# Turning from projections to attention: V in one step, gate steps first, short streams' sums last, seven banks

## The diff under test

Four things. V's four blocks are one step of the list instead of two (in the last group it stands before U(1)). Seven banks (0 to 6) go round for the projections, and the head sums have bank 7 alone. In the last group the short streams' sums (`u_fin`) begin earlier or later by a step, use four more small buffers, and their last DVE operations are no longer given two steps later but at the turn (`u_last`). At the turn the first three gate steps of branch A come before any attention unit, in banks of the projections; the pooling maps of the last group stand between them; and the guard on all engines is replaced, buffer by buffer, by the resources that share its memory (`al_tg`, `al_yt`, `al_PT`, `al_mT`); some buffers change places for that.

```diff
+    al_mT = [rX[NG - 1], r_ub[1], r_ub[1] + r_SS, r_SS + r_ub[0], r_ub[0] + r_ktm + r_vtm]
+    al_tg, al_yt = r_sq[0:2], r_sq[2:4]
+    al_PT = [[r_sq[3]] + r_sl, [r_sl[2]] + r_rst]
...
-    DB = list(range(6))
+    DB = list(range(7))
...
-        sb_ = 6 + cnt["st"] % 2
-        cnt["st"] += 1
+        sb_ = 7
...
-        s_, rs_ = pool_adds(usT, cg, 96, Su[k], Su[k + 1], r_us, r_Su[k], r_Su[k + 1])
+        sb, rsb = (Su, r_Su) if cg < 2 else (Sx, r_Sx)
+        s_, rs_ = pool_adds(usT, cg, 96, sb[k], sb[k + 1], r_us, rsb[k], rsb[k + 1], x3g)
...
-        chain(None, [(2, fin)])
+        u_last[cg] = fin
...
         if g < NG - 1:
-            seq = [K, Vv(0, 1), U(3), Q(0), Vv(2, 3), Q(1), U(2), Q(2, 3), Q(3), U(1), Q(4, 2), Q(5), U(0), Q(6, 1), Q(7, 0)]
+            seq = [K, Vv(0, 1, 2, 3), U(3), Q(0), Q(1), U(2), Q(2, 3), Q(3), U(1), Q(4, 2), Q(5), U(0), Q(6, 1), Q(7, 0)]
         else:
-            seq = [U(3), K, U(2), Vv(0, 1), U(1), Q(0, 3), U(0), Vv(2, 3), Q(1, 2, 3), Q(2, 1, 2), Q(3, 0, 1), Q(4, None, 0), Q(5), Q(6), Q(7)]
+            seq = [U(3), K, U(2), Vv(0, 1, 2, 3), U(1), Q(0), U(0), Q(1, None, 3), Q(2, 3, 2), Q(3, 2, 1), Q(4, 1, 0), Q(5, 0), Q(6), Q(7)]
...
-    for c in (3, 2, 1, 0):
-        step_ya(NG - 1, c)
-    flush_later()
...
-    for b in range(8):
-        run_pend(b)
-    p2guard = P.guard()
-    mtguard = p2guard + out_dmas
...
+    turn = [[], [(3, 4), (2, 1)], [(1, 4), (0, 3)]]
+    lead = [(0, 1), (2, 3), (7, 5)]
     while ai < 40 or units or u1 or u2:
-        u0 = units.pop(0)() if units else None
+        u0 = None
+        c, g = ai // NG, ai % NG
+        gb, pbn = lead[ai] if ai < len(lead) else (6, 7)
+        if ai >= len(lead):
+            u0 = units.pop(0)() if units else None
         if ai < 40:
-            a_gate(ai // NG, ai % NG)
+            a_gate(c, g, gb)
+        if ai == 0:
+            next_step()
+        if ai < 40:
+            a_tanh(c, g, gb)
         if u2:
             unit_tr(u2)
         if u1:
             unit_pv(u1)
         if ai < 40:
-            a_proj(ai // NG, ai % NG)
-            if ai % NG == NG - 1:
-                release(BA + ai // NG)
+            a_proj(c, g, pbn)
+            if ai == 0:
+                next_step()
...
+                for b in range(8):
+                    run_pend(b)
+            if ai == 0:
+                for x in (3, 2, 1, 0):
+                    u_last[x]()
+            a_mul(c, g, pbn)
+            if ai < len(turn):
+                for (yc, bk) in turn[ai]:
+                    step_ya(NG - 1, yc, bk)
+            if g == NG - 1:
+                release(BA + c)
             ai += 1
         u1, u2 = u0, u1
```

More of the change, by code:

```diff
@@ L230, in build @@
     m0 = cur
-    e = scr
+    tg, e = at("tg", [128, GW], F32, scr)
+    yt, e = at("yt", [128, 4, 128], BF16, e)
     PT = []
@@ L235, in build @@
         PT.append(t)
-    yt, e = at("yt", [128, 4, 128], BF16, e)
-    tg, e = at("tg", [128, GW], F32, e)
     assert e <= m0
@@ L265, in build @@
     e = mt_off
[L266 to L269, removed]
+    ub = [None, None]
+    ub[1], e = at("ub1", [128, 4, 16 + GW], F32, e)
     SS = []
@@ L273, in build @@
         SS.append(t)
+    ub[0], e = at("ub0", [128, 4, 16 + GW], F32, e)
     ktm, vtm = [], []
@@ L287, in build @@
     vfs, e = at("vfs", [64, 128], F32, e)
+    Sx = []
+    for i in range(4):
+        t, e = at("Sx%d" % i, [128, 96], F32, e)
+        Sx.append(t)
     assert e <= x4
@@ L333, in build @@
     r_SS = [R("S%d" % i) for i in range(4)]
+    r_Sx = [R("Sx%d" % i) for i in range(4)]
     r_Su = [R("Su%d" % i) for i in range(4)]
     r_PT = [R("PT0"), R("PT1")]
+    al_mT = [rX[NG - 1], r_ub[1], r_ub[1] + r_SS, r_SS + r_ub[0], r_ub[0] + r_ktm + r_vtm]
+    al_tg, al_yt = r_sq[0:2], r_sq[2:4]
+    al_PT = [[r_sq[3]] + r_sl, [r_sl[2]] + r_rst]
     r_yt, r_tg, r_hb = R("yt"), R("tg"), R("hbg")
@@ L345, in build @@
     out_dmas = []
-    cnt = {"sq": 0, "sl": 0, "rst": 0, "bk": 0, "st": 0, "S": 0, "tb": 0}
+    cnt = {"sq": 3, "sl": 0, "rst": 0, "bk": 0, "st": 0, "S": 0, "tb": 0}
     def run_pend(b):
@@ L740, in step_v, with pool_adds @@
                         in_=vt[64 * c2:64 * c2 + 64, 0:ni, 64 * h:64 * h + 64]), r=[rvt], w=[r_V[g][c2][p][h]])
-    def pool_adds(src, cg, L, s0, s1, rs, r0, r1):
+    def pool_adds(src, cg, L, s0, s1, rs, r0, r1, al=[]):
         P.gps(lambda: G.tensor_tensor(out=s0[:, 1:L], in0=src[:, cg, 1:L], in1=src[:, cg, 0:L - 1], op=ALU.add), r=[rs], w=[r0],
-              extra=mguard)
+              extra=mguard + al)
         if cg >= 1:
-            P.gps(lambda: G.tensor_tensor(out=s1[:, 3:L], in0=s0[:, 3:L], in1=s0[:, 1:L - 2], op=ALU.add), r=[r0], w=[r1])
+            P.gps(lambda: G.tensor_tensor(out=s1[:, 3:L], in0=s0[:, 3:L], in1=s0[:, 1:L - 2], op=ALU.add), r=[r0], w=[r1], extra=al)
         if cg >= 2:
@@ L753, in build @@
     ya_f = []
+    u_last = {}
+    x3g = []
     def step_u(g, cg):
@@ L808, in fin, with step_ya @@
                     r=[rs_, r_us], w=[r_ya[NG - 1][cg]])
-        chain(None, [(2, fin)])
-    def step_ya(g, cg):
+        u_last[cg] = fin
+    def step_ya(g, cg, bk=None):
         n = MN[g]
         m0_ = MC0[g] - HALO
-        bk = nb(DB)
+        bk = nb(DB) if bk is None else bk
         P.pe(lambda: T.matmul(ps[:, bk, 0:n], lhsT=Wpw[:, cg, :], rhs=ya[:, cg, m0_:m0_ + n], start=True, stop=True),
@@ L853, in build @@
     need_h("n2", 0)
+    cnt["bk"] = 5
     mguard = P.guard()
@@ L858, in build @@
             samp_setup()
+            x3g.extend([P.last["dve"], P.last["act"], r_xsp[3].w])
         def K():
@@ L901, in build @@
                   r=r_K[NG - 1][0] + r_K[NG - 1][1], w=[r_kn])
-    for b in range(8):
-        run_pend(b)
-    p2guard = P.guard()
-    mtguard = p2guard + out_dmas
+    assert cnt["bk"] % 7 == 0 and cnt["sq"] % 4 == 0, (cnt["bk"] % 7, cnt["sq"] % 4)
     ucnt = {"k": 0}
@@ L923, in unit_scores @@
                 P.act(lambda: S.activation(out=pt[:, a:z, :], in_=ps[:, a:z, :], func=AF.Exp, scale=0.125,
-                                           bias=cv_[:, col:col + 1]), r=[bank[x] for x in range(a, z)] + [r_c], w=[rpt], extra=p2guard)
+                                           bias=cv_[:, col:col + 1]), r=[bank[x] for x in range(a, z)] + [r_c], w=[rpt] + al_PT[k])
         return ("m", pc, pt, rpt)
@@ L943, in samp_scores @@
         P.act(lambda: S.activation(out=pt[:, 0, :], in_=ps[:, 0, :], func=AF.Exp, scale=0.125, bias=cv_[:, C_ZERO:C_ZERO + 1]),
-              r=[bank[0], r_c], w=[rpt])
+              r=[bank[0], r_c], w=[rpt] + al_PT[k])
         P.act(lambda: S.activation(out=pt[0:64, 1, 0:256], in_=ps[0:64, 1, 0:256], func=AF.Exp, scale=0.125,
-                                   bias=cv_[0:64, C_ZERO:C_ZERO + 1]), r=[bank[1], r_c], w=[rpt])
+                                   bias=cv_[0:64, C_ZERO:C_ZERO + 1]), r=[bank[1], r_c], w=[rpt] + al_PT[k])
         return ("s", s, pt, rpt)
@@ L979, in unit_pv @@
                                           in0=v_[:, :, 0:64], in1=d_.unsqueeze(2).to_broadcast([128, k2, 64]), op=ALU.mult),
-                  r=[bank[3 + h], r_dn2[h]], w=[r_yt], extra=p2guard)
+                  r=[bank[3 + h], r_dn2[h]], w=[r_yt] + al_yt)
     def unit_tr(u):
@@ L993, in unit_tr, with a_gate @@
               r=[bank[5]], w=[r_q[pc]])
-    def a_gate(c, g):
+    def a_gate(c, g, gb):
         w, rw = blk(BA + c, 16)
@@ L998, in a_gate, with a_tanh, a_proj @@
         for kc in range(KC):
[L999 to L1004, removed]
+            P.pe(lambda: T.matmul(ps[:, gb, 0:n], lhsT=w[:, kc, :], rhs=hT[:, kc, c0:c0 + n], start=(kc == 0),
+                                  stop=(kc == KC - 1)), r=rw + [rh[g][kc]], w=[bank[gb]], sig=(kc == KC - 1))
+    def a_tanh(c, g, gb):
+        n = MN[g]
+        P.act(lambda: S.activation(out=tg[:, 0:n], in_=ps[:, gb, 0:n], func=AF.Tanh, scale=0.5, bias=hbg[:, c:c + 1]),
+              r=[bank[gb], r_hb], w=[r_tg] + al_tg)
+    def a_proj(c, g, pb_n):
         w, rw = blk(BA + c, 16)
@@ L1008, in a_proj, with a_mul @@
         for x in range(4):
[L1009 to L1012, removed]
+            P.pe(lambda: T.matmul(ps[:, pb_n, 0:n], lhsT=w[:, 8 + x, :], rhs=ya[:, x, mm0:mm0 + n], start=(x == 0),
+                                  stop=(x == 3)), r=rw + [r_ya[g][x]], w=[bank[pb_n]], sig=(x == 3))
+    def a_mul(c, g, pb_n):
+        n = MN[g]
+        P.dve(lambda: V.scalar_tensor_tensor(out=mT[g][:, c, :], in0=tg[:, 0:n], scalar=1.0, in1=ps[:, pb_n, 0:n],
+                                             op0=ALU.add, op1=ALU.mult), r=[r_tg, bank[pb_n]], w=[r_m[g]] + al_mT[g])
     units = [lambda pc=pc: unit_scores(pc) for pc in range(2, NCH - 1)] + [lambda s=s: samp_scores(s) for s in range(2)]
@@ L1025, in build @@
         if ai < 40:
-            a_proj(ai // NG, ai % NG)
-            if ai % NG == NG - 1:
-                release(BA + ai // NG)
+            a_proj(c, g, pbn)
+            if ai == 0:
+                next_step()
```

(7 more changed lines are left out.)

## The program it belongs to

```python
def layer(x, hist, p):
    x = half_swiglu(x, norm_ffn1, ffn1_w_in, ffn1_w_out)
    h = rmsnorm(x, norm_mix)
    u, q, k, v, ga, gb = jnp.split(h @ w_in, SPLITS, axis=-1)
    q = rmsnorm(q.reshape(B, S, N_HEADS, HEAD_DIM), q_norm)
    k = rmsnorm(k.reshape(B, S, N_KV_HEADS, HEAD_DIM), k_norm)
    v = v.reshape(B, S, N_KV_HEADS, HEAD_DIM)
    # ya: causal window means (2, 4, 8, 16 frames) minus u, a 128x128 map per channel group, scale
    # yb: attention of 64-query chunks to their own and the two chunks before, with a sink per head
    ...
    g_a = jax.nn.sigmoid(ga + b_gate[0])
    g_b = jax.nn.sigmoid(gb + b_gate[1])
    x = x + (g_a * (ya @ w_pool_proj) + g_b * (yb @ w_attn_proj)) @ w_out
    return half_swiglu(x, norm_ffn2, ffn2_w_in, ffn2_w_out), new_pool, new_k, new_v
```

## Where the time went without the edit

| | |
|---|---|
| time, median of 3 runs | 1465.07 us (1464.98 to 1467.54) |
| the profiled execution: its time, and the span of its slowest core (core 5) | 1467.47 us, 1466.3 us |
| spans of the 8 cores | 1460.0 to 1466.3 us |
| PE busy | 1433.1 us (98%) |
| DVE, ACT, POOL busy | 620.9 us (42%), 392.5 us (27%), 137.2 us (9%) |
| chain that ended last | PE 94% |
| mean granted clock of PE, by core | 0.996 to 0.999 |

### Profiler output for the unedited kernel

How to read it: one execution, slowest core, us unless ns; L and a number is a source line. 1 busy time by engine, 2 the same in 40 slices (tenths; PEclk the granted TensorE clock), 3 DMA queues, 4 the chain that set the end, 5 groups by cost and what they waited for, 6 DMA issues and landing times.

```text
span 1466.3 us, 23907 instructions; the slowest of 8 cores (1460.0 to 1466.3 us)
## 1 busy us (share of the span) xinstructions
PE 1433.1 (98%) x8317; PEld 786.0 (54%) x8317; DVE 620.9 (42%) x1191; ACT 392.5 (27%) x640; POOL 137.2 (9%) x214
## 2 busy tenths in 40 slices
PE   5999999999999999989999999999999999999998
PEld 2555555555555555545776555555555555555554
DVE  2536226223422585565665344473262262243235
ACT  5620110110011456556554222343101101101110
POOL 2010000000000055560000000000000000000000
PEclk9999999999999999999999999999999999999999
DMA  9743410321012331224111722215304204200014
GB/s 224 171 63 50 73 30 15 64 38 29 1 29 44 115 153 25 33 42 72 31 30 30 225 49 38 72 32 92 65 15 73 35 10 72 44 1 1 1 36 202
DMA packets 43764, 88.85 MB, mean 61 GB/s; under 512 B 25504, under 2 KB 27104, under 8 KB 42368
## 3 DMA queue, kind: packets, MB, share of 16 engines
q0 software_dynamic: 17936, 57.32, 21.8%
q1 hardware_dynamic: 25712, 30.01, 6.2%
HBM read 114.97 MB, written 18.38 MB: 91 GB/s over the span
## 4 chain that ended last, share of the span: by engine, by line
PE 94%; DVE 1%; issue 1%; ACT 1%; POOL 1%; DMA 1%; DVEq 0%; ACTq 0%; POOLq 0%
PE ps L497 44%; PE ps L558 21%; PE ps L999 4%; PE ps L1045 4%; PE ps L1066 4%; PE ps L1050 4%; PE ps L826 3%; PE ps L1009 2%; PE ps L917 1%; PE ps L958 1%; PE ps L440 1%; PE ps L762 1%; DMA X<-xin 1%; DVE hT L454 1%; PE ps L986 0%
## 5 line engine op out<-in xcount | busy, mean ns | idle before, releaser
L497 PE MATMUL ps<-hT,ring 128*128 128x448 bf16 (+1 forms) x3520 | 652.6, 348 | 4.2 <-DVE hT L454 3.9
L497 PEld LDWEIGHTS ps<-hT,ring 128*128 128x128 bf16 x3520 | 345.0, 98 | 309.8 <-issue 9.3
L511 DVE TENSOR_TENSOR Abuf<-ps,sl 128x448 bf16<-128x448 f32 (+1 forms) x220 | 134.0, 611 | 482.3 <-PE ps L497 463.5
L558 PE MATMUL ps<-Abuf,Wo 128*128 128x448 bf16 (+1 forms) x1760 | 330.9, 347 | 0.0
L510 ACT ACTIVATE sl<-ps 128x448 bf16<-128x448 f32 (+1 forms) x220 | 116.7, 533 | 728.0 <-PE ps L497 726.0
L558 PEld LDWEIGHTS ps<-Abuf,Wo 128*128 128x128 bf16 x1760 | 172.2, 98 | 151.1
L562 DVE SCALAR_TENSOR_TENSOR X<-ps,X 128x448 f32<-128x448 f32 (+1 forms) x320 | 195.5, 611 | 115.1 <-PE ps L558 113.4
L386 POOL DMA_DIRECT2D ring<-wst x71 | 38.0, 537 | 932.4 <-PE ps L497 609.1
L454 DVE SCALAR_TENSOR_TENSOR hT<-X,colv,rstd 128x448 bf16<-128x448 f32 (+1 forms) x120 | 77.5, 677 | 38.4 <-ACT rstd L451 38.4
L826 PE MATMUL ps<-hT,ring 128*128 128x448 bf16 (+1 forms) x320 | 65.3, 354 | 4.5 <-DVE ya L805 2.5
L999 PE MATMUL ps<-hT,ring 128*128 128x448 bf16 (+1 forms) x320 | 64.7, 346 | 1.9 <-ACT tg L1001 1.9
(11 more groups left out here) (101 smaller groups left out, 838.1 us busy)
## 6 DMA issues: line engine op xcount, KB each, us to landing
ring<-wst POOLq DMA_DIRECT2D x63, 512.0 KB, 5.8
Wo<-wo POOLq DMA_DIRECT2D x12, 768.0 KB, 10.3
xsp<-X SPq DMA_DIRECT2D x5, 1792.0 KB, 5.8
X<-xsp SPq DMA_DIRECT2D x5, 1792.0 KB, 17.7
X<-xin POOLq DMA_DIRECT2D x8, 896.0 KB, 30.6
y_out<-X SPq DMA_DIRECT2D x6, 896.0 KB, 3.8
ring<-wst POOLq DMA_DIRECT2D x8, 384.0 KB, 8.4
Wo<-wo POOLq DMA_DIRECT2D x4, 512.0 KB, 5.5
```

Of the source, the lines that this page charges most:

```text
L497: P.pe(lambda: T.matmul(ps[:, bks[x][half], 0:n], lhsT=w[:, kc, 128 * half:128 * half + 128], rhs=hT[:, kc, c0s[g]:c0s[g] + n], start=(kc ...
L511: P.dve(lambda: V.tensor_tensor(out=Abuf[:, jj, c0s[g]:c0s[g] + n], in0=ps[:, bu, 0:n], in1=slt[i][:, 0:n], op=ALU.mult), r=[bank[bu], r_s ...
L558: P.pe(lambda: T.matmul(ps[:, bk, 0:n], lhsT=Wo[b][:, jj, 128 * m:128 * m + 128], rhs=Abuf[:, jj, c0s[g]:c0s[g] + n], start=(jj == 0), sto ...
```

## Measured

New time over old: 0.9923, so faster.

The changed kernel took 1455.36 us (median of 4 runs, 1454.38 to 1456.26); the kernel before took 1465.97 us in the same comparison. The ratio is 0.9923, 95% interval 0.9911 to 0.9935. The profiled execution has a span of 1455.2 us on its slowest core (core 6), the kernel before 1466.3 us (core 5).

A forecast was written before the change was run, and what follows sets the result against it. TensorE, busy 98% of the span, was taken to bound the kernel. Waits 4.3, halved clock 1.8 and the turn 2.6, less 0.8 in the first group, gave 7.9 us off 1465: 1457.5 us, range 1453 to 1462.5.

The forecast's parts named there:

- the largest term: Last token group, query projections: two waits of TensorE, 1.8 us and 2.5 us, would go, together 4.3 us.
- the sum: Whole kernel: 4.3 + 1.8 + 2.6 - 0.8 = 7.9 us gained of 1465.
- The two waits, 4.3 us: Last token group: query projections wait 1.8 us for V's copies, 2.5 us for VectorE behind GpSimd; both go.
- 1.8 us of halved clock: Last group, after the 2.5 us wait: matmuls at halved clock, with short ones about 1.8 us, go with the wait.
- the wait for V: Last group: a query projection waits 1.8 us for V's copies out of its bank; one step and seven banks remove it.
- the second wait: Last group: a query projection waits 2.5 us for VectorE behind the short streams' sums on GpSimd; moving them removes it.
- The turn, 2.6 us gained with 2 us of waits left: Projections to attention: about 4.6 us lost; three gate steps fill it, 2 us left by chained operations, 2.6 gained.
- the slow first scores: At the turn: slow scores, counted with the gate step and shorter waits in about 4.6 us of loss.
- the slow first gate step: At the turn: the first gate step takes 2.34 us where 1.2 would do, part of about 4.6 us.
- The first group, 0.8 us lost: First group: V's cast (0.55 us) goes ahead of the key's product; the head sums' 2.0 us wait may grow 0.8 us.
- just enough: Head sums of the projections: the forecast held that one bank for them is just enough.
- The way to the other side: Projections: single sums bank makes each step wait 0.2 us for ScalarE, 8 us over 40, 1469 us; slower: chance 0.04.

## Review

### Why the prediction was right, and where its reasons were not

The forecast was 1457.5 us (1453 to 1462.5); 1455.36 us was measured. The direction, the range and the largest term hold. The cause was only half seen, and the sum came out near by some luck: with the old guard on all engines put back alone, and everything that the sum counts left in place, the kernel took 1468.59 us.

**Main cause.** Three things that need one another. First, the last group's projections got 6.4 us shorter on the slowest cores (28.81 to 22.44 us from their first to their last step; 27.1 to 28.8 before and 22.4 after over all eight), because no query projection waits any more for V's copies or for DVE standing behind POOL, and no halved clock follows. Second, the loop after them no longer waits for the last operation of every engine and for all stores (the narrower claims), so the earlier arrival is kept: the changed kernel with only that waiting put back took 1468.59 us against 1466.87 us before the change, all gain lost, in one wait of 12.5 us, although its projections still took 22.44 us. Third, three gate steps stand first at the turn: with the old order alone the kernel took 1462.11 us, some 6.5 us more. The first needs its parts together: V in one step with seven banks alone made the kernel 0.18% slower, the deferral of the short streams' sums alone left it where it was (ratio 1.0009), and with the deferral alone undone it took 1460.58 us.

Two things stay open. The 12.5 us were a wait for POOL's copies of K, and these are late because the change itself puts V's copies ahead of K's in SP's queue (K's landed in 2.2 us before, in 16.3 after); how much the old guard costs with K's copies first was not run. Nor were the narrower claims alone, or the changed kernel with V in two steps and six banks, so the share of each is not known by itself.

**The two waits, 4.3 us, and 1.8 us of halved clock behind them: right in size on the slowest cores.** 6.1 us forecast, 6.4 measured there, but 4.7 to 4.8 on the six other cores: on four of these the clock fell already behind the wait for V and the second wait was 0.8 to 1.0 us instead of 2.5, on two it did not fall. So the 1.8 us did not always go with the wait. Wrong was to add the waits up as if each could be had by itself. With V's wait removed alone, the next wait grew from 2.5 to 4.0 us, since PE came sooner while DVE stood for the same sum on POOL.

**The turn, 2.6 us gained with 2 us of waits left: near the size (3.3 us on the cores shown; the median of the eight cores went from 148.6 to 144.3 us), by another way.** The forecast counted the slow first scores and the slow first gate step (2.34 us instead of 1.2) as time to be won. On the slowest core they were not: two other cores of the kernel before had full clock there, and their turn and loop were as long (148.54 us against 148.64), since PE then waited 1.46 us for the first tanh instead of 0.71. What set the turn before was the chain through DVE and ACT (scaling of the pooling results, first scores, exponentials, table load, tanh); three gate steps that need no scores take PE off it. The waits left at the turn are 1.33 + 1.90 us on the slowest core, the second 0 to 1.9 us by core; it comes from a pooling store that has not landed when the fourth group's gate product wants its memory, and was not foreseen. About 1.4 us are won at the loop's far end, which the forecast did not have: three gate steps taken to the front are three fewer after the last attention unit, where before the change each waited 0.17 to 0.52 us on the single gate bank and tanh buffer.

**The step that failed: the narrower claims were left out of the sum.** The forecast took the turn as a matter of order and table loads and gave the old guard no price; only a 1.7 us wait stood there in the profile. That wait was short because PE came late and K's copies had landed: POOL's copies of K ran at 666.49 us without a wait. In the profile before, SP issued its last store at 666.32 us, which took 7.8 us to land, and the first gate product ran at 675.33, so it could not have come much more than 1 us earlier; on two of the eight cores it already waited for that store. Without the narrower claims the same projections, with the old order, end in 1472.18 us. With them and the old order it is 1462.11 us, and the gate steps first bring the rest.

**The first group, 0.8 us lost: near the size (1.1 us), but hidden by the clock.** There the waits for the head sums rose from one of 2.0 us to two, 3.3 us in all, so one sums bank was not "just enough". From the first K projection to the second group's, the stretch took 20.8 us before on the four cores whose clock stayed full, and 21.9 after on all eight: the new steps cost 1.1 us. On the slowest core it still went from 22.38 to 21.94 us, since its clock was halved there before (16 matmuls in 3.98 us instead of 2.34) and not after.

**The way to the other side, 0.2 us per query step from the single sums bank: not seen.** After the first group one head sum waits, 1.08 us in the third group on the slowest core, and none on another core; the other query steps show no such wait.

### What to carry to other kernels

Where a guard on all engines or all stores stands between two stages, look when the last DMA behind it lands: a faster stage ahead of it may win nothing until each buffer waits only for what shares its memory. Moving a step also moves its copies in their queue: here V's went ahead of K's, and what waits for K's ran at 672 us instead of 666. Waits on one path do not add up; take one away and the next can grow by nearly as much, so judge a change by the stretch between two marks that lie outside all of them, and on all cores: a slow stretch costs its time only where no other wait behind it takes it up. And steps that need nothing of the stage before can fill a turn, here three gate steps while the last sums settle; look also at what their going does to the place they came from.

### What the runs showed of the hardware that was not expected

About 3 of the 11 us won on the slowest core are clock. Before, core 5 spent about 1.6 + 1.8 + 2.0 = 5.4 us more on matmuls at half rate in three places (granted clock 0.77 in 660 to 665 us), but cores that kept full clock in one of these places were faster by 1.6 us in the first group (20.8 against 22.4 us), by 1.7 in the last group's projections (27.1 against 28.8) and by only 0.1 at the turn: there PE waited for ACT instead. On cores 1 and 4 the clock fell behind that wait for ACT, and there it cost 1.6 us (150.2 against 148.6). The four cores that lost time so (1, 3, 4 and 5) had spans of 1464.3 to 1466.3 us, the others 1460.0 to 1462.1. After, the clock was 1.00 from 545 to 690 us on all eight cores, although up to 7.6 us of waits remained.

A wait of about 2 us can go either way. In the kernel before, behind the 2.0 us wait of the first group the matmuls were at half rate on cores 1, 3, 4 and 5 (clock 0.89 in 545 to 560 us, 1.00 on the other four); behind the 1.85 us wait for V on cores 1, 2, 4 and 7 and not on the other four; behind the 2.5 us wait for DVE on cores 3 and 5 and not on 0 and 6; behind a wait of 1.46 us for the tanh on cores 1 and 4 and not on 2 and 7. In the kernel after, no wait of 1.3 to 1.9 us was followed by half rate; waits of 4.0, 5.6 and 12.5 us in the experiments were, on the cores shown (eight matmuls in 2.86, 3.19 and 3.19 us, instead of 1.68). The Trainium skill, "TensorE: Matmul & The Clock Gate", section "What's actually happening", says that the gate's monitor is not tied to the kernel's start, so that the same kernel shows slow matmuls in other numbers from run to run. The eight cores, which differ behind the same waits, agree with that.

A small DMA's time to landing went with when it was issued: K's four copies of 56 KB landed in 2.2 us before and in 16.3 us after, when they were issued behind V's, at 652 us instead of 643, into the time of the weight loads (DMA share 0.35 in 643 to 647 us before, 1.05 in 652 to 662 us after). V's copies of 24 KB show the same the other way: 14.6 us when issued from 652.6 us on before, 6.0 us from 646 us on after. The Trainium skill, "DMA: Bandwidth & Descriptors", section "Queues, rings and completion order", says that the DMA engines take turns between the queues that have work; that would fit, but no run here separates the queue's order from the sharing of the engines, so which of the two costs the 14 us stays open.
